# A hybrid mLSTM and sparse-attention block on eight Trainium2 cores: the round-robin merge of two instruction streams replaced by a list scheduler over the whole program

## The chip, the cores and the metric

The kernel runs as one program on all 8 cores of one Trainium2 chip. The metric is the device time of the slowest core in microseconds (us). Engines are called by the profile's names: PE (TensorE matmul), PEld (TensorE weight load), DVE (VectorE), ACT (ScalarE), POOL (GpSimd) and SP (SyncE, which issues most DMAs).

## What is computed

One decoder block over x of shape 4 x 8192 x 1024. Two token mixers run side by side on the same normed input: an mLSTM with 4 heads (a recurrence over chunks) and a sparse attention (NSA: a compressed, a selected and a sliding-window branch, 8 query heads in 2 key/value groups of head size 64). Their outputs are gated, projected, added to x and followed by a SwiGLU FFN and a last norm.

```python
proj = rms_norm(x, norm1_g) @ w_in + b_in
(m_qk, m_v, m_o, m_i, m_f, n_q, n_kv, n_g, gate_a, gate_b) = split(proj)
y_a = mlstm_branch(m_qk, m_v, m_o, m_i, m_f, ...)     # causal conv + silu on q, k; recurrence; norm per head
y_b = nsa_branch(n_q, n_g, n_kv, ...)                 # o = g0*o_cmp + g1*o_slc + g2*o_win
merged = sigmoid(gate_a) * (y_a @ w_branch_a) + sigmoid(gate_b) * (y_b @ w_branch_b)
x = x + merged @ w_out
h = rms_norm(x, norm2_g)
x = x + (silu(h @ w_ffn_gate) * (h @ w_ffn_up)) @ w_ffn_down
return rms_norm(x, norm_f_g)
```

In the selected branch each query block of 128 keeps 16 of the 128 key blocks of 64 tokens; the kernel computes all key tiles up to the diagonal and adds a large negative mask to those not selected.

## The kernel before

**Division of the work.** Two cores share one batch element. Both walk over all 8192 tokens in 32 groups g of two 128-token tiles (256 tokens), since both need the recurrence's state and all keys and values, but each core computes outputs for one tile of each group only (its own tile, index `ti = 1`). Weights are cast to bf16 in HBM first; phase one (L645) projects the keys and values to be compressed, a small MLP (L655 and following) compresses them, and then comes the main loop (L1116).

**The main loop** has for each group an attention part `A_part(g)` (L952) and a mixer part `B_part(g)` (L792), and for every four groups a `dense_tail` (L711) over the four own tiles (512 tokens: gates, branch and output projections, FFN, last norm).

- `B_part(g)` starts with `prep_x` (L619): transposes of the own tile of x, squares and norms, normed transposes into `hnT`, and the load of the next x by `load_x` (L614). Then come the input and forget gates from the small weight block, v, o and the values of the attention, a causal convolution over q and k in eight chunks (L890 to L906: five DVE operations, a tanh on ACT, one more on DVE), the new selected and window keys (`kslcT`, `kwinT`), and the mLSTM (L914 to L948: for both tiles and four heads a transpose of k, and for the own tile scores, output with its abs, reciprocal, copy, square, log and exponential; then the state update through a copy `dtmp` on ACT, scaled by `decbc`). Weights come through `wtile` (L605), DMAs on SP's queue into a ring of slots.
- `A_part(g)` has items of two halves, `A` (scores, mask, exponential) and `B` (value matmuls): the compressed branch, whose result selects the key blocks (`fin_cmp`, L964, a long DVE chain), five window key tiles, and 2g+2 key tiles of the selected branch (`att_pair`, L1036). For a key tile, two key/value groups (`gi` 0 and 1) sit in rows 0 to 63 and 64 to 127 of the array, so each score matmul (`kslcT`) and each mask matmul (`negselT`) uses 64 rows; the program writes the two of a kind one behind the other (L1055 to L1061). Item i+1's `A` is issued ahead of item i's `B`. At its end `fin_att` (L994) adds the branches into yb.
- `ytr_a(g)` (L697) and `ytr_b(g)` (L704) transpose the own tile's mixer outputs ya and yb for the tail; `nq_part(g)` (L784) makes the queries.

**What sets the order.** `Prog` records every operation with the buffers that it reads and writes. `Prog.op` gives each a semaphore token and works out its waits at the moment of recording, so the order in which operations are recorded is the order on each engine. `A_part(g)` and `B_part(g+1)` are captured as two lists and merged (L136) in proportion to their lengths, except where g is the last of four; there A, the tail and B(g+1) follow one another. PSUM has eight banks: 0 and 1 serve B, the transposes, queries and the tail in turn; 2, 3, 6 and 7 the scores of A; 4 and 5 its accumulators. Which bank an operation has is fixed when it is captured.

All matmuls are recorded by the helper `MM` (L355), transposes by `TR` (L358), ACT work by `ACT` (L367), DVE work by L373 to L387 and DMAs by L393, so these are the lines that rows of the trace show; buffers carved out of one arena all read `sb_arena`.

## Time and profile before

| | us |
|---|---|
| median of the two runs | 8799.7 |
| the two runs | 8747.34 and 8852.07 |
| the profiled execution | 8835.11 |
| its span (core 6, the slowest) | 8833.6 |
| spans of the eight cores | 8766.8 to 8833.6 |

The two runs differ by 1.2%, and the profiled execution lies between them. Its span is the time of the slowest core from first to last instruction; all rows are of that core. Busy time is only a share: stages with different limits follow one another, so the profile is read stage by stage, with the windows and the timeline.

### The profile page before, as it was taken

How to read it: one execution, taken by the hardware profiler on the slowest of the kernel's cores; microseconds unless marked ns; L12 is line 12 of the kernel's file. 1: busy time of each engine (PE TensorE's matmuls, PEld its weight loads, DVE VectorE, ACT ScalarE, POOL GpSimd, SP SyncE). 2: the span in 40 equal slices, each digit the busy share in tenths (PEclk: the TensorE clock that was granted, in tenths of full speed). 3: DMA queues.
4: the chain of work that ended last, by engine and by line, in shares of the span. 5: the costliest groups of instructions: out<-in, count | busy, mean ns of one | idle time of the engine just before them, and what ended most of it. 6: DMA issues, size and time to landing. Idle time of an engine off the chain costs nothing.

```text
span 8833.6 us, 107908 instructions; the slowest of 8 cores (8766.8 to 8833.6 us)
## 1 busy us (share of the span) xinstructions
PE 6104.6 (69%) x33581; PEld 2732.4 (31%) x33581; DVE 2550.4 (29%) x7216; ACT 3230.6 (37%) x6595; POOL 250.1 (3%) x414
## 2 busy tenths in 40 slices
PE   0055865585668576876777677857786778858877
PEld 0022122232333233333333333323332333323333
DVE  0000024323432334233322432323323332332323
ACT  0066022312341244214442445135532556135651
POOL 0100000000000000000000000000000000000000
PEclk9955556686667666766788668967797778967889
DMA  7521112222112121121112111221112111221102
GB/s 110 91 71 67 29 46 91 70 100 84 65 70 98 72 80 70 73 86 73 75 63 110 46 73 44 103 96 51 70 72 86 46 73 44 103 82 62 58 31 93
DMA packets 142173, 646.66 MB, mean 73 GB/s; under 512 B 13585, under 2 KB 51729, under 8 KB 82866
## 3 DMA queue, kind: packets, MB, share of 16 engines
q1 hardware_dynamic: 103058, 585.09, 18.3%
q0 software_dynamic: 38560, 54.67, 3.6%
q8 instruction: 288, 4.72, 0.2%
q14 instruction: 267, 2.19, 0.1%
HBM read 660.81 MB, written 54.66 MB: 81 GB/s over the span
## 4 chain that ended last, share of the span: by engine, by line
PE 55%; DVE 13%; ACT 12%; DMA 9%; issue 9%; DVEq 1%; ACTq 0%; SPq 0%; POOL 0%; POOLq 0%
PE ps_bank L355 51%; ACT sb_arena L367 9%; DVE sb_arena L381 5%; PE ps_bank L358 4%; DMA sb_arena<-winT 3%; DVE sb_arena L378 2%; DMA winT<-w_in 1%; DVE sb_arena L373 1%; DVE sb_arena L374 1%; DMA y<-sb_arena 1%; DMA sb_arena<-x 1%; ACT L367 1%; DVEq L184 1%; DMA wgT<-wg 1%; DMA wuT<-wu 1%
## 5 line engine op out<-in xcount | busy, mean ns | idle before, releaser
L355 PE MATMUL ps_bank<-sb_arena 128*128 128x512 bf16 (+4 forms) x14336 | 3457.7, 382 | 958.6 <-ACT sb_arena L367 268.9
L367 ACT ACTIVATE sb_arena<-ps_bank 128x512 bf16<-128x512 f32 (+2 forms) x2908 | 1554.6, 581 | 2035.3 <-PE ps_bank L355 1859.1
L355 PEld LDWEIGHTS ps_bank<-sb_arena 128*128 128x128 bf16 (+2 forms) x14336 | 1424.6, 110 | 2814.6 <-issue 2208.6
L358 PE MATMUL ps_bank<-sb_cf,sb_arena 128*128 128x128 f32 (+1 forms) x1856 | 540.7, 391 | 662.1 <-ACT sb_arena L367 523.7
L355 PE MATMUL ps_bank<-sb_vslc,sb_arena 128*128 128x65 bf16 x8448 | 812.2, 210 | 151.2 <-ACT sb_arena L367 121.5
L378 DVE TENSOR_TENSOR sb_arena<-sb_arena,ps_bank 128x512 f32<-128x512 f32 (+1 forms) x752 | 514.1, 687 | 1210.0 <-PE ps_bank L355 1184.0
L367 ACT ACTIVATE sb_arena<-sb_arena 128x256 f32<-128x256 f32 (+4 forms) x728 | 422.8, 589 | 992.3 <-DVE sb_halo L387 667.7
L355 PEld LDWEIGHTS ps_bank<-sb_vslc,sb_arena 128*128 128x128 bf16 x8448 | 573.4, 107 | 525.7 <-issue 453.3
L367 ACT ACTIVATE sb_arena<-ps_bank,sb_pvt 128x256 bf16<-128x256 f32 (+3 forms) x864 | 422.8, 489 | 804.9 <-PE ps_bank L355 537.4
L355 PE MATMUL ps_bank<-sb_negselT,sb_cb 64*128 64x512 bf16 x2112 | 619.1, 445 | 0.0
L381 DVE SCALAR_TENSOR_TENSOR sb_arena<-sb_arena,sb_pvt 128x256 f32<-128x256 f32 (+2 forms) x960 | 511.0, 537 | 335.1 <-ACT sb_arena L367 241.4
L355 PE MATMUL ps_bank<-sb_arena,sb_kslcT 64*128 64x512 bf16 x2112 | 597.6, 447 | 0.0
L358 PEld LDWEIGHTS ps_bank<-sb_cf,sb_arena 128*128 128x128 f32 (+1 forms) x1856 | 298.9, 196 | 903.9 <-issue 889.0
L355 PE MATMUL ps_bank<-sb_arena,sb_cf 128*128 128x512 f32 (+1 forms) x388 | 207.1, 670 | 387.6 <-DMA sb_arena<-gm 384.3
L367 ACT ACT_TABLE_LOAD x99 | 127.0, 1283 | 731.2 <-DMA sb_arena<-x 412.5
L387 POOL CAST sb_Cbf<-sb_stateF 128x257 bf16<-128x257 f32 x256 | 104.0, 406 | 5432.0 <-DVE sb_ktok L387 5034.1
L373 DVE TENSOR_SCALAR sb_rs<-ps_bank 128x2 f32<-128x2 f32 (+1 forms) x256 | 40.1, 157 | 663.4 <-PE ps_bank L355 635.0
L355 PEld LDWEIGHTS ps_bank<-sb_arena,sb_cf 128*128 128x128 f32 (+1 forms) x388 | 68.4, 208 | 513.1 <-issue 512.2
L381 DVE SCALAR_TENSOR_TENSOR sb_stateF<-sb_stateF,sb_decbc,sb_arena 128x257 f32<-128x257 f32 x256 | 124.3, 486 | 199.4 <-ACT sb_arena L367 199.3
L355 PEld LDWEIGHTS ps_bank<-sb_arena,sb_kslcT 64*128 64x128 bf16 x2112 | 128.4, 95 | 158.7 <-issue 69.8
L367 ACT ACTIVATE sb_arena<-ps_bank,sb_scT 128x256 bf16<-128x256 f32 x256 | 121.6, 475 | 152.7 <-PE ps_bank L355 139.4
L355 PE MATMUL ps_bank<-sb_arena,sb_ktok 128*128 128x257 bf16 x256 | 96.2, 376 | 109.6 <-DVE sb_ktok L387 90.9
(134 smaller groups left out, 3838.9 us busy)
## 6 DMA issues: line engine op xcount, KB each, us to landing
sb_arena<-winT SPq DMA_DIRECT2D x289, 1024.0 KB, 6.1
sb_arena<-x SPq DMA_DIRECT2D x128, 512.0 KB, 4.4
sb_arena<-wgT SPq DMA_DIRECT2D x40, 1024.0 KB, 6.4
sb_arena<-wuT SPq DMA_DIRECT2D x40, 1024.0 KB, 4.9
sb_arena<-wd2T SPq DMA_DIRECT2D x40, 1024.0 KB, 5.1
sb_arena<-winT SPq DMA_DIRECT2D x32, 576.0 KB, 6.6
sb_arena<-waT SPq DMA_DIRECT2D x16, 1024.0 KB, 4.8
sb_arena<-wbT SPq DMA_DIRECT2D x16, 1024.0 KB, 5.6
```

The lines of the kernel that those rows point to most:

```text
L184: e.wait_ge(sems[k], v)
L355: P.op("pe", lambda e: e.matmul(out, lhsT=lhsT, rhs=rhs, start=start, stop=stop, skip_group_check=skip), r, w)
L358: P.op("pe", lambda e: e.transpose(out, in_, ident), r, w)
L367: return e.activation(out=out, in_=in_, func=func, scale=scale, **kw)
L373: return e.tensor_scalar(out=out, in0=in0, scalar1=s1, scalar2=None, op0=op0)
L374: return e.tensor_scalar(out=out, in0=in0, scalar1=s1, scalar2=s2, op0=op0, op1=op1)
L378: P.op(eng, lambda e: e.tensor_tensor(out=out, in0=in0, in1=in1, op=op), r, w)
L381: P.op(eng, lambda e: e.scalar_tensor_tensor(out=out, in0=in0, scalar=scalar, in1=in1, op0=op0, op1=op1), r, w)
L387: P.op(eng, lambda e: e.tensor_copy(out=out, in_=in_), r, w)
```

## The change

From phase one on, everything is captured in one list. For the groups that were merged, the list has A(g), `ytr_a`, `ytr_b`, B(g+1) and `nq_part(g+1)` one behind the other; nothing is dealt together by hand. Then `Prog.schedule` puts the list in a new order and it is recorded in that order. The scheduler works out the true dependences from the buffers, keeps a window of the 160 first unscheduled operations, and issues each time the one that by its model can start first (at a tie the earlier in the window). The model has a cost for each operation by kind and size, a latency of 1.0 us between engines and 0.05 us on the same engine, and 1.3 us on ACT for a change of function table, which is charged but not used in the choice. Buffers and banks stay as they were captured.

```diff
-    def merge(a, b):
-        out = []
-        i = j = 0
-        while i < len(a) or j < len(b):
-            if j >= len(b) or (i < len(a) and i * len(b) <= j * len(a)):
-                out.append(a[i])
-                i += 1
+    def schedule(lst, W=160):
+        LAT = 1.0
...
+        window = list(range(min(W, n)))
+        nxt = len(window)
+        order = []
+        while window:
+            best = -1
+            bt = INF
+            for i in window:
+                e = eng_of[i]
+                t = eng_free.get(e, 0.0)
+                ok = True
+                for p in preds[i]:
+                    f = fin[p]
+                    if f is None:
+                        ok = False
+                        break
+                    f += LAT if eng_of[p] != e else 0.05
+                    if f > t:
+                        t = f
+                if ok and t < bt:
+                    bt = t
+                    best = i
+            o = lst[best]
+            kind, eng, cost, tag = o[0], o[1], o[6], o[7]
+            if kind == "dma":
+                eng_free[eng] = bt + 0.1
+                fin[best] = bt + cost
             else:
+                if eng == "act" and tag is not None and tag != cur_tab[0]:
+                    cost += 1.3
+                    cur_tab[0] = tag
+                fin[best] = bt + cost
+                eng_free[eng] = bt + cost
+            order.append(o)
+            window.remove(best)
+            if nxt < n:
+                window.append(nxt)
+                nxt += 1
+        return order
...
         def MM(out, lhsT, rhs, start=True, stop=True, r=(), w=(), skip=False):
+            n = int(np.prod(rhs.shape[1:]))
...
+                 cost=(0.06 if n <= 65 else 0.12 + 0.00028 * n))
...
         for g in range(NG):
             if g % OB != OB - 1:
+                A_part(g)
                 ytr_a(g)
-                la = P.capture(lambda: A_part(g))
-                lb = P.capture(lambda: B_part(g + 1))
-                P.replay(Prog.merge(la, lb))
+                ytr_b(g)
+                B_part(g + 1)
                 nq_part(g + 1)
-                ytr_b(g)
...
+        lst = P.cap
+        P.cap = None
+        P.replay(Prog.schedule(lst))
```

The other costs of the model: a transpose 0.19, ACT 0.25 + 0.0006 per element of a row, DVE 0.15 to 0.2 + 0.0005 to 0.0009 per element, a DMA 2.0 + bytes/250,000, all in us.

**How the order moves.** First the selected branch in the last attention that is merged with a mixer (A(30) with B(31)), on PE before. The banks 2, 3, 6 and 7 are scores, 4 and 5 value accumulators of A; bank 0 is B's.

```order
L355 MATMUL ps_bank2<-sb_arena,sb_kslcT 128x512
L355 MATMUL ps_bank0<-sb_arena 128x512
L355 MATMUL ps_bank3<-sb_arena,sb_kslcT 128x512
L355 MATMUL ps_bank2<-sb_negselT0,sb_cb 128x512
L355 MATMUL ps_bank3<-sb_negselT1,sb_cb 128x512
L355 MATMUL ps_bank0<-sb_arena 128x512 x2
L355 MATMUL ps_bank4<-sb_vslc,sb_arena 128x65 x2
L355 MATMUL ps_bank0<-sb_brow,sb_cb 128x512
L355 MATMUL ps_bank4<-sb_vslc,sb_arena 128x65 x2
L355 MATMUL ps_bank5<-sb_vslc,sb_arena 128x65 x4
```

The same branch on PE after, in the last attention, where the pattern is plainest (it is the same in A(30)):

```order
L414 MATMUL ps_bank2<-sb_arena,sb_kslcT 128x512
L414 MATMUL ps_bank4<-sb_vslc,sb_arena 128x65
L414 MATMUL ps_bank2<-sb_negselT0,sb_cb 128x512
L414 MATMUL ps_bank4<-sb_vslc,sb_arena 128x65
L414 MATMUL ps_bank6<-sb_arena,sb_kslcT 128x512
L414 MATMUL ps_bank4<-sb_vslc,sb_arena 128x65
L414 MATMUL ps_bank6<-sb_negselT0,sb_cb 128x512
L414 MATMUL ps_bank4<-sb_vslc,sb_arena 128x65
L414 MATMUL ps_bank5<-sb_vslc,sb_arena 128x65
L414 MATMUL ps_bank3<-sb_arena,sb_kslcT 128x512
L414 MATMUL ps_bank5<-sb_vslc,sb_arena 128x65
L414 MATMUL ps_bank3<-sb_negselT1,sb_cb 128x512
```

Before, the halves' two mask matmuls (`negselT0`, `negselT1`) are neighbours and B's matmuls stand between A's; after, all rows are of A, the scores and mask of one half (bank 2, then 6) come with a value matmul between each two, and the other half (bank 3) follows later.

The end of A(30) and the start of B(31), on PE after. The rows of L418 are transposes of f32 tiles, the first four those of yb, the others B's transposes of x; the 4x256 matmuls are B's gates.

```order
L414 MATMUL ps_bank4<-sb_vslc,sb_arena 128x65 x4
L414 MATMUL ps_bank5<-sb_vslc,sb_arena 128x65 x4
L418 MATMUL ps_bank0<-sb_cf,sb_arena 128x128 x9
L418 MATMUL ps_bank1<-sb_cf,sb_arena 128x128
L418 MATMUL ps_bank0<-sb_cf,sb_arena 128x128
L418 MATMUL ps_bank1<-sb_cf,sb_arena 128x128 x2
L418 MATMUL ps_bank0<-sb_cf,sb_arena 128x128 x2
L418 MATMUL ps_bank1<-sb_cf,sb_arena 128x128 x2
L418 MATMUL ps_bank0<-sb_cf,sb_arena 128x128 x2
L418 MATMUL ps_bank1<-sb_cf,sb_arena 128x128 x2
L418 MATMUL ps_bank0<-sb_cf,sb_arena 128x128 x2
L414 MATMUL ps_bank1<-sb_arena 4x256
```

Before, B's rows stood among A's from its first item on, as in the first piece; now its first gate matmul comes behind A's last value matmul.

ACT in the mLSTM of one group, before: `decbc` rows are the state copies `dtmp`, `scT` the abs, `t1s` with 128x256 the output's copy, `junk` its square.

```order
L367 ACTIVATE sb_arena<-ps_bank0,sb_decbc 128x257 x4
L367 ACTIVATE sb_t1s0<-ps_bank1,sb_scT 128x1
L367 ACTIVATE sb_arena<-ps_bank1,sb_t1s0 128x256
L367 ACTIVATE sb_junk,sb_ssq0<-sb_arena 128x256
L367 ACTIVATE sb_t1s0<-sb_ssq0 128x1
L367 ACTIVATE sb_t1s0<-sb_t1s0 128x1
L367 ACTIVATE sb_arena<-ps_bank0,sb_decbc 128x257
```

The same after:

```order
L427 ACTIVATE sb_arena<-ps_bank0,sb_decbc 128x257 x5
L427 ACTIVATE sb_t1s0<-ps_bank1,sb_scT 128x1
L427 ACTIVATE sb_arena<-ps_bank1,sb_t1s0 128x256
L427 ACTIVATE sb_junk,sb_ssq0<-sb_arena 128x256
L427 ACTIVATE sb_t1s0<-sb_ssq0 128x1
L427 ACTIVATE sb_t1s0<-sb_t1s0 128x1
L427 ACTIVATE sb_arena<-ps_bank0,sb_decbc 128x257
```

The fifth state copy, of the first head with an output, has moved ahead of that head's abs, and so has each following one.

The queue of SP at the start of one group, before (x are the next inputs, winT the mixer's weights, 128x2304 its small block), and then after:

```order
L393 DMA sb_arena<-wd2T 128x2048
L393 DMA sb_arena<-x 128x1024 x2
L393 DMA sb_arena<-winT 128x2304
L393 DMA sb_arena<-winT 128x4096 x8
L393 DMA sb_arena<-x 128x1024 x2
```

```order
L456 DMA sb_arena<-wd2T 128x2048
L456 DMA sb_arena<-winT 128x2304
L456 DMA sb_arena<-winT 128x4096 x4
L456 DMA sb_arena<-x 128x1024 x2
L456 DMA sb_arena<-winT 128x4096 x4
```

The small block and four large ones have moved ahead of the x loads.

## Rows read from the trace of the kernel before

**Rows 1.** Busy time of each engine over the span, its share, and instructions.

```profile
PE 6104.6 (69%) x33581; PEld 2732.4 (31%) x33581; DVE 2550.4 (29%) x7216; ACT 3230.6 (37%) x6595; POOL 250.1 (3%) x414
```

**Rows 2.** Windows, merged stretches: length, busy time by engine, PEclk, DMA share, GB/s.

```profile
1311.90:1717.10 405.20, 233.64 (x1206) 116.32 (x1205) 171.11 (x584) 134.66 (x313) 9.75 (x24) 0.60 0.24 85
...
7890.10:8440.40 550.30, 452.44 (x3356) 212.46 (x3355) 178.35 (x584) 322.70 (x675) 9.76 (x24) 0.77 0.17 62
sum 3796.60, PE 2813.25 PEld 1342.74 DVE 1406.28 ACT 1840.21 POOL 78.05; mean PE 351.66 PEld 167.84 DVE 175.78 ACT 230.03 POOL 9.76
```

**Rows 3.** Windows, the eight attention parts that stand alone.

```profile
1717.10:1753.60 36.50, 18.68 (x172) 8.57 (x172) 14.85 (x57) 15.64 (x29) 0.00 (x0) 0.72 0.09 30
...
8440.40:8548.20 107.80, 85.35 (x874) 39.06 (x874) 14.88 (x57) 77.60 (x148) 0.00 (x0) 0.85 0.03 11
sum 582.20, PE 420.66 PEld 191.58 DVE 118.81 ACT 375.15 POOL 0.00; mean PE 52.58 PEld 23.95 DVE 14.85 ACT 46.89 POOL 0.00
```

**Rows 4.** Windows, mixer parts that stand alone with their queries.

```profile
4804.00:4924.80 120.80, 58.60 (x295) 32.15 (x295) 41.65 (x129) 36.12 (x88) 3.78 (x9) 0.57 0.23 88
...
sum 978.10, PE 468.78 PEld 254.70 DVE 335.92 ACT 289.01 POOL 29.70; mean PE 58.60 PEld 31.84 DVE 41.99 ACT 36.13 POOL 3.71
```

**Rows 5.** Timeline, selected branch in A(31): start, us, engine, line, operation, [idle before].

```profile
8498.87 9.45 ACT L367 ACTIVATE sb_arena<-ps_bank 128x512 bf16<-128x512 f32 x17
...
8501.53 0.39 PE L355 MATMUL ps_bank<-sb_arena,sb_kslcT 64*128 64x512 bf16 x2
...
8501.76 0.38 PE L355 MATMUL ps_bank<-sb_negselT,sb_cb 64*128 64x512 bf16 x2
...
8502.07 0.51 PE L355 MATMUL ps_bank<-sb_vslc,sb_arena 128*128 128x65 bf16 x8
...
8502.51 0.39 PE L355 MATMUL ps_bank<-sb_arena,sb_kslcT 64*128 64x512 bf16 x2
```

**Rows 6.** Timeline, the end of A(15), yb's transposes and the tail's first squares.

```profile
4528.65 0.28 PE L355 MATMUL ps_bank<-sb_vslc,sb_arena 128*128 128x65 bf16 x4 [0.21 <-ACT sb_arena L367]
...
4532.16 0.63 PE L358 MATMUL ps_bank<-sb_cf,sb_arena 128*128 128x128 f32 x4 [2.78 <-DVE sb_arena L378]
...
4532.76 9.46 PE L355 MATMUL ps_bank<-sb_arena,sb_cf 128*128 128x512 f32 x16
```

**Rows 7.** Timeline, B(16): SP's weight issues behind x, and the first gate matmuls.

```profile
4818.23 2.42 SPq L393 DMA_DIRECT2D sb_arena<-winT  x5
...
4824.84 3.57 PE L355 MATMUL ps_bank<-sb_arena 128*4 128x256 bf16 x16 [7.39 <-DMA sb_arena<-winT]
```

**Rows 8.** Costliest groups: mask matmuls, ACT table loads (busy us, mean ns, idle before).

```profile
L355 PE MATMUL ps_bank<-sb_negselT,sb_cb 64*128 64x512 bf16 x2112 | 619.1, 445 | 0.0
...
L367 ACT ACT_TABLE_LOAD x99 | 127.0, 1283 | 731.2 <-DMA sb_arena<-x 412.5
```

**Rows 9.** Timeline, two lone 64-row matmuls in a merged stretch (g=8), full clock.

```profile
3148.62 0.39 PE L355 MATMUL ps_bank<-sb_arena,sb_kslcT 64*128 64x512 bf16 x1
...
3149.15 0.39 PE L355 MATMUL ps_bank<-sb_negselT,sb_cb 64*128 64x512 bf16 x1
```

**Rows 10.** Timeline, a lone 64-row matmul at half clock (g=18).

```profile
5292.66 0.61 PE L355 MATMUL ps_bank<-sb_arena,sb_kslcT 64*128 64x512 bf16 x1
```

**Rows 11.** Window around rows 9; the 1.00 is PEclk.

```profile
3146.00:3152.00 6.00, 6.00 (x44) 2.80 (x43) 4.03 (x11) 2.48 (x5) 0.00 (x0) 1.00 0.00 0
```

**Rows 12.** Timeline, convolution of B(16): the DVE operation behind a tanh.

```profile
4877.59 0.43 DVE L381 SCALAR_TENSOR_TENSOR sb_arena<-sb_arena 128x256 bf16<-128x256 f32 x1 [0.69 <-ACT sb_arena L367]
```

**Rows 13.** Timeline, mLSTM of B(16): output matmul, square, state copy, next output matmul.

```profile
4906.14 0.38 PE L355 MATMUL ps_bank<-sb_arena,sb_stm 128*128 128x257 bf16 x1 [0.72 <-DVE sb_stm L378]
...
4908.65 0.42 ACT L367 ACTIVATE sb_junk<-sb_arena 128x256 bf16<-128x256 f32 x1
...
4909.65 0.46 ACT L367 ACTIVATE sb_arena<-ps_bank,sb_decbc 128x257 f32<-128x257 f32 x1
...
4911.25 0.38 PE L355 MATMUL ps_bank<-sb_arena,sb_stm 128*128 128x257 bf16 x1 [0.73 <-DVE sb_stm L378]
```

More of the change, by code:

```diff
@@ L128, in replay @@
     def replay(self, lst):
-        for kind, eng, fn, reads, writes, sembuf in lst:
+        for kind, eng, fn, reads, writes, sembuf, cost, tag in lst:
             if kind == "op":
@@ L135, in merge @@
     @staticmethod
-    def merge(a, b):
-        out = []
-        i = j = 0
-        while i < len(a) or j < len(b):
-            if j >= len(b) or (i < len(a) and i * len(b) <= j * len(a)):
-                out.append(a[i])
-                i += 1
-            else:
-                out.append(b[j])
-                j += 1
-        return out
-    def op(self, eng, fn, reads=(), writes=()):
+    def schedule(lst, W=160):
+        LAT = 1.0
+        n = len(lst)
+        lastw = {}
+        readers = {}
+        preds = [None] * n
+        for i, o in enumerate(lst):
+            rb = _flat(o[3])
+            wb = _flat(o[4])
+            ps = set()
+            for bf in rb:
+                w = lastw.get(id(bf))
+                if w is not None:
+                    ps.add(w)
+            for bf in wb:
+                w = lastw.get(id(bf))
+                if w is not None:
+                    ps.add(w)
+                ps.update(readers.get(id(bf), ()))
+            for bf in rb:
+                readers.setdefault(id(bf), []).append(i)
+            for bf in wb:
+                lastw[id(bf)] = i
+                readers[id(bf)] = []
+            ps.discard(i)
+            preds[i] = tuple(ps)
+        eng_of = [o[1] for o in lst]
+        fin = [None] * n
+        eng_free = {}
+        cur_tab = [None]
+        window = list(range(min(W, n)))
+        nxt = len(window)
+        order = []
+        INF = float("inf")
+        while window:
[21 more added lines that the diff above has]
+                fin[best] = bt + cost
+            else:
+                if eng == "act" and tag is not None and tag != cur_tab[0]:
[9 more added lines that the diff above has]
+        return order
@@ L149, in op @@
+    def op(self, eng, fn, reads=(), writes=(), cost=0.3, tag=None):
         if self.cap is not None:
-            self.cap.append(("op", eng, fn, reads, writes, None))
+            self.cap.append(("op", eng, fn, reads, writes, None, cost, tag))
             return
@@ L354, in MM @@
         def MM(out, lhsT, rhs, start=True, stop=True, r=(), w=(), skip=False):
-            P.op("pe", lambda e: e.matmul(out, lhsT=lhsT, rhs=rhs, start=start, stop=stop, skip_group_check=skip), r, w)
+            n = int(np.prod(rhs.shape[1:]))
+            P.op("pe", lambda e: e.matmul(out, lhsT=lhsT, rhs=rhs, start=start, stop=stop, skip_group_check=skip), r, w,
+                 cost=(0.06 if n <= 65 else 0.12 + 0.00028 * n))
         def TR(out, in_, ident, r=(), w=()):
-            P.op("pe", lambda e: e.transpose(out, in_, ident), r, w)
+            P.op("pe", lambda e: e.transpose(out, in_, ident), r, w, cost=0.19)
         def ACT(out, in_, func, r=(), w=(), scale=1.0, bias=None, accum=None):
@@ L367, in f @@
                 return e.activation(out=out, in_=in_, func=func, scale=scale, **kw)
-            P.op("act", f, r, w)
+            P.op("act", f, r, w, cost=0.25 + 0.0006 * int(np.prod(out.shape[1:])),
+                 tag={AF.Ln: "ln", AF.Tanh: "tanh", AF.Silu: "silu", AF.Sigmoid: "sig"}.get(func))
         def TS(eng, out, in0, s1, s2, op0, op1=None, r=(), w=()):
@@ L386, in CP @@
             else:
-                P.op(eng, lambda e: e.tensor_copy(out=out, in_=in_), r, w)
+                P.op(eng, lambda e: e.tensor_copy(out=out, in_=in_), r, w, cost=0.15 + 0.0005 * int(np.prod(out.shape[1:])))
         def MS(eng, ap, val, w=()):
@@ L392, in DMA @@
         def DMA(eng, out, in_, r, w, sem):
-            P.dma(eng, lambda e: e.dma_start(out=out, in_=in_), r, w, sem)
+            nb = int(np.prod(out.shape)) * (2 if out.dtype == BF16 else 4)
+            P.dma(eng, lambda e: e.dma_start(out=out, in_=in_), r, w, sem, cost=2.0 + nb / 250e3)
         def dram_tb(name):
```

12 lines of the change are left out of this document (7 added, 5 removed).

## The prediction, made before the changed kernel had run

> **What bounds the kernel now.** I read the page's busy shares first, then the windows of the three kinds of mixer stretch, then the timeline inside each. No engine is full: TensorE (PE) is busy 69% of the span, ACT 37% [rows 1]. So order and waits decide, stage by stage. The profiled execution took 8835 us for a span of 8834; the two runs have a median of 8800, 35 less. All sums below are made against 8835.
>
> A merged stretch holds three pairs of attention A(g) and mixer B(g+1), dealt into one another. The eight of them last 3797 us for 24 pairs, from 405 for the first to 550 for the last [rows 2]. Every fourth A and every fourth B stand alone. The eight lone A take 582 us, 36.5 for g=3 up to 107.8 for g=31 [rows 3]: 72.8 on average, at g=17, and (107.8-36.5)/28 = 2.55 more per group. The eight lone B take 978 us, 122.3 each; there PE is busy 59 and DVE 42 of 121, at a granted clock of 0.57 [rows 4]. B is a chain of latencies, and dealing A into it is what hides A.
>
> Inside a lone A, one step over a key tile of the selected branch (two score matmuls, two mask matmuls, eight value matmuls, two exponentials) is bound by ACT: 17 exponentials stand without a gap in 9.45 us, 0.556 each, 1.11 per step. PE keeps pace because the two score matmuls, which use 64 rows each, start together (one row "x2"; the masks come 0.23 us later, the values 0.31 after those) [rows 5].
>
> **Part 1: the cover is lost.** The new planner sees 160 unscheduled operations in the order of the program. That order is now A(g) whole and then B(g+1). A late A has over a thousand operations, so B enters the window only at its end, and there its transposes wait for a bank that the transposes of yb, which close A, hold. Counted over the printed order, B(29)'s 254 matmuls were dealt over 1051 matmul positions before; now only five stand before A(28)'s last. Worked out as lone stretches: A at the mean g of the 24 pairs, 15, is 72.8-2x2.55 = 67.7; B is 122.3; between the start of an A's last value matmuls (4528.7) and the end of yb's transposes (4532.8) lie 4 [rows 6]. 24 x (67.7+122.3+4) = 4656, against 3797: +859. The start of B (transposes of the own tile, squares and norms of x) can still run in A's tail. From the start of a lone B (4804.0, rows 4) to the issue of its weights (4818.2, rows 7) are 14 us; about half of that stands before the normed transposes, and yb's transposes block half of this, so I take 4 off each of 24: -96 (bounds 0 and 24 x 7 = -170).
>
> **Part 2: the 64-row pairs are torn apart.** The planner's cost has no term for two half-array matmuls that run together. In the printed order both score matmuls of one half now stand with value matmuls between all of them. Counted over the program (4224 score and mask matmuls of the selected branch, 2112 masks among them [rows 8]): 3449 stood next to their other half before, 18 do now, and 4008 stand alone between 128-row matmuls. The trace has such lone ones where B was dealt in at full clock: from one lone 64-row matmul to the next, with one 256-column matmul between, are 0.53 us [rows 9]. The 256 columns by themselves are half of the 0.23 that a pair of 512 takes in rows 5, 0.11; that leaves 0.42 for a lone one, 0.23 its columns and 0.2 two changes between 64 and 128 rows. A value matmul (65 columns) is 65/512 x 0.23 = 0.03; the eight in rows 5 take 0.44 with one such change and a short wait in it. A step then costs PE 4 x 0.42 + 8 x 0.03 = 1.9 us, more than ACT's 1.11, so PE becomes the bound: +0.79 per step. There are 2112/2 = 1056 steps: +834. Below, it is nothing, if waits already hide it. Above, at half clock, where a lone one's row lasts 0.61 against 0.39 [rows 10], a step is 4 x (0.42+0.22) + 8 x 0.05 = 3.0: +2000. I take the value at full clock, since PE is then never idle in these steps, and where PE was densest the granted clock was 1.00 [rows 11].
>
> The rows show the pairs starting together and about 0.1 us lost at each change between 64 and 128 rows. The Trainium skill, "TensorEngine Tiling (Array Packing)", Key Properties, says the same in general, that tiles execute in parallel and that changing the tiling mode drains TensorE, but gives no price for the drain. By its doubling alone a step would cost PE 4 x 0.23 + 8 x 0.03 = 1.16, about ACT's time, and this part would be +50; with the change that the rows price it is +834. That is why this rule speaks against the change.
>
> **Part 3: B itself gets shorter.** Four pieces, for each of 32.
> - Weights. SP issued the next x loads, which wait for the last reader of x, ahead of B's first weights; PE then waits 7.39 us, of which 6.6 lie between issue and first use [rows 7]. In the new SP order the small weight block and four more stand ahead of x: -6.6 (bounds 0 and -7.4).
> - Convolution. DVE waits 0.69 us for each tanh, with eight chunks [rows 12]; now the next chunk's first operations stand in that gap: 8 x 0.6 = -4.8.
> - mLSTM. A head's cycle is 5.1 us (4906.14 to 4911.25). The state copy (0.46, at 4909.65), which frees a bank for the next head's scores, stands behind the square of the output (4908.65) and its log and exponential [rows 13]. In the new ACT order it stands ahead of them, and ahead of the abs too: the scores come 1.4 us earlier, the abs some 0.5 later. Four heads x 0.9 = 3.6, and 1.4 for the four state-only heads: -5 (bounds -2 and -10).
> - Against it: the planner puts two accumulations on the only two banks in lockstep, so both evacuations come at once. Some 12 such pairs at 0.3 us, a guess at half an evacuation's 0.48 with its signals: +4 (bounds 0 and +9).
>
> Sum -12.4, x 32 = -397. Bounds for B as a whole: 90 us to 125.
>
> **Part 4: the dense tail.** Its eight sums of squares (PE row of 9.46 us for 16 passes [rows 6]) can now be dealt into the A before it; PE must still do them, in an A that is now bound by PE: -7 each, -56. Counting switches in the new ACT order by the functions that reloaded before gives 115 table loads for 99, 1.28 each [rows 8]: +20. -36 in all. In phase one and in the compression the order changes little: the waits there are on one x buffer. 0, within 30 either way.
>
> **Sum.** 859 - 96 + 834 - 397 - 36 = +1164. 8835 + 1164 = 9999; against the median of the runs, 35 lower, about 9960 us.
>
> **The rivals.**
> - *Torn pairs cost nothing*: ACT's 1.11 per step hides them. For it: rows 5 show PE waiting for ACT in a lone A. Against it: the lone ones in rows 9 cost their full time, back to back. 9960-834 = 9130.
> - *Low clock in the torn steps*: fewer columns pass in each microsecond of PE. For it: merged stretches were granted 0.60 to 0.77 [rows 2]. Against it: 1.00 in the dense one [rows 11]. With half of the 1056 steps at 3.0 instead of 1.9: +580, 10,540; all of them, over 11,000. The Trainium skill, "TensorE: Matmul & The Clock Gate", has activity of PE release the throttle, which by itself would favour the full clock here.
> - *B stays as long as it was*: the planner's latency of 1.0 us between engines, against waits of 0.7 for a tanh and its signals in rows 12, makes an order that saves nothing net: +397, 10,360.
> - *The other side*: lookahead makes B dense. Its place is the convolution and the mLSTM chain, its price that B falls from 122 toward its PE time of 59 [rows 4]. All else as above, it decides where 32 B save 1164+397 = 1561, 49 each, at a B of 73; at 60 the time is 9960+397-32x62 = 8370. Against it: the two banks keep their old order, so no chain can start before the one that holds its bank.
>
> **How the numbers follow.** The forecast 0.62 (own range 9550 to 10,300); torn pairs free 0.11; low clock 0.11; B not shorter 0.12; other side 0.04. The range 9400 to 10,600 leaves out the free pairs and the other side below and the worst clock above, together less than 2 in 10. A difference of about 2% is what a measurement of this kernel can tell from none. Faster by over 2%: 0.03, most of the other side; within: 0.03, the rest of it and free pairs with a short B; slower: 0.94.
>
> **What would show it.** After: the timeline of the last A shows score and mask rows "x1", 0.3 to 0.4 us apart, and ACT with gaps between exponentials; a last A near 160 us instead of 108; each A ending before B's first gate matmul; a B near 110 us, its PE wait for winT gone, its convolution chunks about 3.6 us apart and its heads about 4.2. Wrong if the last A stays under 125 (pairs free), if steps take 3 us at a clock near 0.5, or if A and B still overlap for more than some 10 us per group.

## The result and the profile after

The changed kernel took 10,765 us (median of 11 runs, 10,701 to 10,811) against 8832 us for the kernel before (10 runs). The ratio is 1.220, with a 95% interval of 1.215 to 1.226: 1933 us slower. The forecast was slower by about 1130 us, to 9960, with a range up to 10,600. The sign was right, the size and the range were not. In some executions, whatever the kernel, the cores of one die (0 to 3 or 4 to 7) are granted a lower clock and take longer; the experiments' times are medians of the executions without that, with their number, and the stage sums of pairs_kept, whose profile has it, are of a core on the other die.

The profiled execution took 10,826 us. Busy time of the engines over its span (core 5), to be held against [rows 1]:

```profile
PE 8128.2 (75%) x33581; PEld 3238.5 (30%) x33581; DVE 2491.9 (23%) x7216; ACT 3390.3 (31%) x6611; POOL 249.5 (2%) x414
```

PE has the same 33,581 instructions and 2024 us more busy time, about as much as the kernel lost. An engine that does the same work in more time ran it at a lower clock or lost something inside the work. The windows by stage say where; first those from A(g) to the lone A behind it (formerly the merged stretches), the last of them and the sum of all eight, then the lone A, the lone B (seven, without the first), and the tails:

```profile
9347.20:10294.00 946.80, 788.88 (x3363) 304.26 (x3364) 171.26 (x585) 349.48 (x675) 9.70 (x24) 0.55 0.09 32
sum 5371.70, PE 4175.20 PEld 1705.74 DVE 1376.86 ACT 1946.19 POOL 77.59; mean PE 521.90 PEld 213.22 DVE 172.11 ACT 243.27 POOL 9.70
...
10294.00:10519.90 225.90, 221.32 (x891) 76.93 (x892) 15.20 (x60) 91.04 (x154) 0.00 (x0) 0.52 0.02 5
sum 1080.80, PE 1048.56 PEld 369.54 DVE 119.08 ACT 446.78 POOL 0.00; mean PE 131.07 PEld 46.19 DVE 14.89 ACT 55.85 POOL 0.00
...
sum 705.50, PE 414.48 PEld 214.56 DVE 282.99 ACT 224.50 POOL 26.32; mean PE 59.21 PEld 30.65 DVE 40.43 ACT 32.07 POOL 3.76
...
sum 2390.80, PE 1910.65 PEld 735.52 DVE 662.25 ACT 422.61 POOL 93.89; mean PE 238.83 PEld 91.94 DVE 82.78 ACT 52.83 POOL 11.74
```

The same two sums of the kernel before: its seven lone B without the first, and its tails.

```profile
sum 852.00, PE 411.93 PEld 223.61 DVE 291.41 ACT 252.19 POOL 26.45; mean PE 58.85 PEld 31.94 DVE 41.63 ACT 36.03 POOL 3.78
...
sum 2279.20, PE 1883.29 PEld 758.48 DVE 682.77 ACT 412.12 POOL 93.90; mean PE 235.41 PEld 94.81 DVE 85.35 ACT 51.52 POOL 11.74
```

| stage | before | after | difference |
|---|---|---|---|
| up to the first A | 1312 | 1264 | -48 |
| 24 pairs of A and B | 3797 [rows 2] | 5372 | +1575 |
| 8 lone A | 582 [rows 3] | 1081 | +499 |
| 7 lone B | 852 | 706 | -146 |
| 8 tails | 2279 | 2391 | +112 |

Lone A got nearly twice as long though no cover could be lost there: the last is 226 us instead of 107.8, its PE busy 221 of them at a granted clock of 0.52, where [rows 3] has 85 at 0.85. Its timeline, to be held against [rows 5]:

```profile
10450.76 0.60 PE L414 MATMUL ps_bank<-sb_negselT,sb_cb 64*128 64x512 bf16 x1
...
10451.30 0.24 PE L414 MATMUL ps_bank<-sb_vslc,sb_arena 128*128 128x65 bf16 x1
...
10451.47 0.60 PE L414 MATMUL ps_bank<-sb_arena,sb_kslcT 64*128 64x512 bf16 x1
10451.52 0.60 ACT L427 ACTIVATE sb_arena<-ps_bank 128x512 bf16<-128x512 f32 x1 [0.70 <-PE ps_bank L414]
...
10452.01 0.24 PE L414 MATMUL ps_bank<-sb_vslc,sb_arena 128*128 128x65 bf16 x1
...
10452.18 0.60 PE L414 MATMUL ps_bank<-sb_negselT,sb_cb 64*128 64x512 bf16 x1
```

Every 64-row matmul stands alone ("x1"), the next one starts 0.71 us later with one value matmul between (10450.76 to 10451.47), and ACT waits 0.70 us for PE. Their rows last 0.60, the mark of the lower clock level (0.61 in [rows 10], 0.39 in [rows 9]). Four of them and the other values make (225.9-107.8)/64 = 1.85 us more for each of 64 key tiles, by this estimate 2.96 in all.

In B(16) the weights' wait is gone: the gate matmuls wait 0.77 us for ACT and no longer 7.39 for a DMA [rows 7], and the x loads are issued just ahead of them. Two convolution chunks take 6.58 us between their tanhs (5198.40 to 5204.98), and heads are 5.16 apart, where [rows 13] has 5.11:

```profile
5152.36 0.81 SPq L456 DMA_DIRECT2D sb_arena<-x  x2
...
5153.26 3.57 PE L414 MATMUL ps_bank<-sb_arena 128*4 128x256 bf16 x16 [0.77 <-ACT sb_arena L427]
...
5198.40 0.42 ACT L427 ACTIVATE sb_arena<-sb_arena 128x256 f32<-128x256 f32 x1 [2.53 <-DVE sb_arena L442]
...
5204.98 0.42 ACT L427 ACTIVATE sb_arena<-sb_arena 128x256 f32<-128x256 f32 x1 [2.54 <-DVE sb_arena L442]
...
5229.07 0.38 PE L414 MATMUL ps_bank<-sb_arena,sb_stm 128*128 128x257 bf16 x1 [1.65 <-DVE sb_ktok L449]
...
5234.23 0.38 PE L414 MATMUL ps_bank<-sb_arena,sb_stm 128*128 128x257 bf16 x1 [1.65 <-DVE sb_ktok L449]
```

### The profile page after: what moved, and what is told of

It reads as the page before. It is cut to its first block, busy times and chain, and to the rows that moved or that the text cites. A ratio compares the mean times of both kernels' runs of the same rounds, so it can differ in the third digit from the quotient of the medians.

```text
span 10824.2 us, 109130 instructions; the slowest of 8 cores (10725.2 to 10824.2 us)
## 1 busy us (share of the span) xinstructions
PE 8128.2 (75%) x33581; PEld 3238.5 (30%) x33581; DVE 2491.9 (23%) x7216; ACT 3390.3 (31%) x6611; POOL 249.5 (2%) x414
## 4 chain that ended last, share of the span: by engine, by line
PE 62%; DVE 13%; ACT 9%; issue 9%; DMA 6%; DVEq 1%; POOL 0%; ACTq 0%; SPq 0%; POOLq 0%
PE ps_bank L414 58%; ACT sb_arena L427 7%; DVE sb_arena L442 4%; PE ps_bank L418 3%; DVE sb_arena L439 3%; DVE sb_arena L434 1%; DMA winT<-w_in 1%; ACT L427 1%; DVE sb_arena L435 1%; DMA sb_arena<-x 1%; ACT sb_t1s L427 1%; DMA y<-sb_arena 1%; DMA sb_arena<-wbT 1%; DVE sb_arena L449 1%; DVEq L242 1%
## 5 line engine op out<-in xcount | busy, mean ns | idle before, releaser
L414 PE MATMUL ps_bank<-sb_arena 128*128 128x512 bf16 (+4 forms) x14336 | 3359.5, 396 | 993.2 <-DVE sb_arena L434 347.5
L427 ACT ACTIVATE sb_arena<-ps_bank 128x512 bf16<-128x512 f32 (+2 forms) x2908 | 1664.5, 583 | 3498.1 <-PE ps_bank L414 3139.4
L414 PE MATMUL ps_bank<-sb_arena,sb_kslcT 64*128 64x512 bf16 x2112 | 1267.4, 600 | 0.9 <-ACT sb_arena L427 0.9
L414 PE MATMUL ps_bank<-sb_negselT,sb_cb 64*128 64x512 bf16 x2112 | 1265.2, 602 | 0.0
L414 PE MATMUL ps_bank<-sb_vslc,sb_arena 128*128 128x65 bf16 x8448 | 1210.1, 240 | 8.2 <-ACT sb_arena L427 5.9
L414 PEld LDWEIGHTS ps_bank<-sb_vslc,sb_arena 128*128 128x128 bf16 x8448 | 654.3, 118 | 1706.6 <-issue 1704.5
L418 PE MATMUL ps_bank<-sb_cf,sb_arena 128*128 128x128 f32 (+1 forms) x1856 | 539.6, 411 | 661.2 <-ACT sb_arena L427 518.0
L449 DVE COPY sb_arena<-ps_bank 128x128 f32<-128x128 f32 (+1 forms) x160 | 50.5, 364 | 2722.2 <-PE ps_bank L414 2571.0
L418 PEld LDWEIGHTS ps_bank<-sb_cf,sb_arena 128*128 128x128 f32 (+1 forms) x1856 | 287.7, 206 | 905.0 <-issue 904.5
L418 PE MATMUL ps_bank<-sb_cb,sb_arena 128*128 128x128 bf16 x512 | 117.1, 288 | 268.3 <-ACT sb_arena L427 162.4
L414 PEld LDWEIGHTS ps_bank<-sb_arena,sb_kslcT 64*128 64x128 bf16 x2112 | 212.3, 101 | 210.9 <-issue 53.1
L414 PEld LDWEIGHTS ps_bank<-sb_negselT,sb_cb 64*128 64x128 bf16 x2112 | 213.3, 101 | 135.6 <-issue 6.6
```

Of the source, the lines that this page charges most:

```text
L414: P.op("pe", lambda e: e.matmul(out, lhsT=lhsT, rhs=rhs, start=start, stop=stop, skip_group_check=skip), r, w, cost=(0.06 if n <= 65 else ...
L418: P.op("pe", lambda e: e.transpose(out, in_, ident), r, w, cost=0.19)
L427: return e.activation(out=out, in_=in_, func=func, scale=scale, **kw)
L449: P.op(eng, lambda e: e.tensor_copy(out=out, in_=in_), r, w, cost=0.15 + 0.0005 * int(np.prod(out.shape[1:])))
```

## The experiments

"Changed" is the kernel after the change; stage sums are made over the same stages as above. The times of before beside them are from the same chip as the experiment.

**Pairs kept.** In the changed kernel, the score and mask matmuls of a key tile become one unit for the planner (`units` joins neighbours in the list with the same tag and adds their costs, reads and writes; a unit is ready when all its members are).

```diff
                 def A():
+                    unit[0] = ("u", jq, br, kt)
                     bsl = [atp.next(), atp.next()]
...
+                    unit[0] = None
                     pts = []
...
-        P.replay(Prog.schedule(lst))
+        P.replay(Prog.flatten(Prog.schedule(Prog.units(lst))))
```

> The changed kernel with one edit: the score and mask matmuls of one key tile (both halves, window and selected branch) are one unit that the planner can't take apart. Theory T (torn 64-row pairs, which also run at the lower clock level, made attention long): the 32 attention parts fall from 3954 us to about 2210, the last from 226 to about 110 with a granted clock of 0.8 or more, the tails from 2391 back to about 2280; in all 10,765 - 1744 - 111 = about 8,910 (8,800 to 9,050). Rival R (attention is slow because it lost its cover: alone, it waits and is granted the lower clock, whatever the order of its matmuls): the last attention stays over 180 us and the total over 10,000.

Measured: 9166 us (1 run; all six lie between 9136 and 9230) against 8804 (2 runs). The window of the last A and the sum of the 24 pairs on core 2 (span 9031), and two rows of the last A's timeline on core 5:

```profile
8622.90:8741.60 118.70, 97.23 (x901) 45.11 (x902) 16.39 (x59) 84.48 (x156) 0.00 (x0) 0.91 0.03 10
...
sum 4178.30, PE 2687.01 PEld 1319.02 DVE 1374.26 ACT 1860.32 POOL 78.13; mean PE 335.88 PEld 164.88 DVE 171.78 ACT 232.54 POOL 9.77
```

```profile
8757.65 0.39 PE L442 MATMUL ps_bank<-sb_arena,sb_kslcT 64*128 64x512 bf16 x2
8757.88 0.38 PE L442 MATMUL ps_bank<-sb_negselT,sb_cb 64*128 64x512 bf16 x2
```

1599 of the 1933 us are gone by this one edit. The last A is 119 us at 0.91, the pairs run together again, and R falls. The lone A sum is 627 us and the 24 pairs 4178: tearing cost 454 + 1193 = 1647, 1.56 us for each of 1056 steps. What is left of the pairs, 4178 against 3797, is the lost cover less the shorter B. The total is outside the expected 8,800 to 9,050. Core 2 took 9031 us, 121 over 8910: the 32 attention parts take 2299 instead of 2210 (the last 119 instead of 110: the planner bunches two key tiles, and ACT waits 0.5 to 0.6 us between the bunches), the tails 2249 instead of 2280, and the changed kernel's profile, with which this compares, is itself 60 over its median. The other 135 up to the 9166 have no profile of their own.

**The kernel before, torn.** Only the order inside A is changed: the next item's matmuls go one half after the other, with a value matmul behind each.

```diff
+                        for gi in range(2):
+                            for m in range(n2):
+                                seq.append(pa[2 * m + gi])
+                                seq.append(pb_.pop(0))
+                            seq.append((ea, eb)[gi])
+                            seq += [pb_.pop(0) for _ in range(4 - n2)]
```

> The kernel before, merge and all, with one edit: in the selected branch the matmuls of the next key tile's scores and masks are issued one half after the other with one value matmul between each two, as the planner does. T: a step costs PE 3.0 us at the lower clock instead of 1.1; the last attention, which is alone, goes from 108 to about 220 us; the merged stretches have some 980 us of idle PE to take part of the 2000; total 10,200 to 10,800. R: cover and clock of the merged stretches stay as they are, and ACT hides the rest: under 9,300.

Measured: 10,279 us (2 runs) against 8804, inside T's range. The last A and the sum of the merged stretches:

```profile
9720.90:9951.10 230.20, 212.54 (x873) 71.21 (x873) 15.14 (x58) 87.16 (x148) 0.00 (x0) 0.51 0.01 5
...
sum 4747.00, PE 4023.91 PEld 1600.95 DVE 1424.05 ACT 1911.22 POOL 77.61; mean PE 502.99 PEld 200.12 DVE 178.01 ACT 238.90 POOL 9.70
```

With the old merge and all of B's cover, tearing alone makes the kernel 1475 us slower, with the last A at a clock of 0.51. So neither the new planner nor the lost cover is needed for it.

**The torn order with 128 rows.** In the changed kernel, each score and mask matmul of the selected branch takes all 128 rows. Each bank then gets the sum of both groups' scores: the split between the groups is left out. The mask tiles' other half is filled with zeros, so each mask stays its own group's.

```diff
+        for gi in range(2):
+            MS("pool", negselT[gi].t[:, :], 0.0, [negselT[gi]])
...
-                            MM(out4(bsl[gi]), kslcT.t[pb:pb + 64, kt * 128:(kt + 1) * 128], rhs_q(pb, c0), True, False, [kslc_b[kt], nqT], [bsl[gi]])
+                            MM(out4(bsl[gi]), kslcT.t[:, kt * 128:(kt + 1) * 128], nqT.t[:, :, :], True, False, [kslc_b[kt], nqT], [bsl[gi]])
...
-                            MM(out4(bsl[gi]), cb.t[pb:pb + 64, B_W + (kt % 32) * 128:B_W + (kt % 32 + 1) * 128],
-                               bc4(negselT[gi].t[pb:pb + 64, q64 * 128:(q64 + 1) * 128]), False, kt != jq, [cb, negselT[gi]], [bsl[gi]])
+                            MM(out4(bsl[gi]), cb.t[:, B_W + (kt % 32) * 128:B_W + (kt % 32 + 1) * 128],
+                               bc4(negselT[gi].t[:, q64 * 128:(q64 + 1) * 128]), False, kt != jq, [cb, negselT[gi]], [bsl[gi]])
```

> The changed kernel with its torn order, but each score and mask matmul of the selected branch takes all 128 rows (both key/value groups are summed, which leaves out the split between the groups; number of matmuls, columns and order are the same). T, if the half-filled array is what lowers the clock and costs the changes: a step costs PE 4 x 0.23 + 0.24 = 1.2 us, granted clock near 1.0 in the attention, the last attention about 115 us, total 8,950 to 9,100. Rival S (the scattered order itself, value matmuls of 65 columns between long ones, is slow and slow-clocked whatever the rows): steps stay near 3 us at half clock, total near 10,700. Between them: steps of 2.2 at the lower clock without the changes, total near 9,900.

Measured: 8946 us (1 run) against 8804. The last A's window, and two rows of the timeline in it:

```profile
8525.30:8624.90 99.60, 94.77 (x864) 51.84 (x878) 14.08 (x57) 80.50 (x152) 0.00 (x0) 0.90 0.03 12
```

```profile
8550.01 0.38 PE L414 MATMUL ps_bank<-sb_arena,sb_kslcT 128*128 128x512 bf16 x1
...
8550.25 0.38 PE L414 MATMUL ps_bank<-sb_negselT,sb_cb 128*128 128x512 bf16 x1
```

The same scattered order, the same number of matmuls and columns, and the last A takes 100 us at 0.90. A long matmul and a value matmul now start 0.24 us apart together (8550.01 to 8550.25) instead of 0.71. S falls: it is the 64 rows, not the scatter. The last A is even shorter than the 107.8 of [rows 3].

**Halves apart, fewer changes.** The kernel before; score and mask of one half, four values, then the other half and four values.

```diff
+                        for gi in range(2):
+                            seq += [pa[2 * m + gi] for m in range(n2)]
+                            seq.append((ea, eb)[gi])
+                            seq += [pb_.pop(0) for _ in range(4)]
```

> The kernel before with one edit, as before_torn, but with the cuts elsewhere: the score and mask matmul of one half, then four value matmuls, then those of the other half and four value matmuls. The halves can't run together, and there are two changes between 64 and 128 rows per half tile pair instead of four. Last attention 108 us in the kernel before, 230 in before_torn (3.0 us a step). If losing the concurrency is nearly all: 4 x 0.44 + 8 x 0.055 = 2.2 at the lower clock plus four changes 0.4 = 2.6, about 200 us. If the number of changes decides: 1.2 at full clock plus 0.4 = 1.6, about 145 us. If one after the other but uninterrupted is enough for the pair to overlap: 1.1, 110 us.

Measured: 9555 us (1 run) against 8811 (3 runs). The last A's window and a piece of its timeline:

```profile
9068.70:9268.00 199.30, 182.29 (x873) 55.20 (x873) 15.14 (x58) 87.12 (x148) 0.00 (x0) 0.53 0.02 6
```

```profile
9171.16 0.61 PE L355 MATMUL ps_bank<-sb_arena,sb_kslcT 64*128 64x512 bf16 x1
9171.56 0.63 PE L355 MATMUL ps_bank<-sb_negselT,sb_cb 64*128 64x512 bf16 x1
9172.12 0.40 PE L355 MATMUL ps_bank<-sb_vslc,sb_arena 128*128 128x65 bf16 x4
9172.46 0.60 PE L355 MATMUL ps_bank<-sb_arena,sb_kslcT 64*128 64x512 bf16 x1
```

199 us, the 200 of the first case. The score takes 0.40 and the mask with its change 0.56; half a step is 1.30 (9171.16 to 9172.46). Halving the changes saved 31 of 230 us; 92 over [rows 3] remain with the halves alone at the lower clock. What halves alone would cost at the full clock no run shows, so these 92 are not split between the lost concurrency and the clock.

**The pieces by which B got shorter**, each alone in the kernel before. In `weights_first` the call of `load_x` stands behind the blocks of v and o. In `copy_ahead` the state matmul and its copy stand ahead of the abs. In `conv_pipelined` the last DVE operation of a chunk is issued in the next chunk:

```diff
-            prep_x(g, g + 1 if g + 1 < NG else None, (g % OB) * 128)
+            prep_x(g, None, (g % OB) * 128)
...
+            if g + 1 < NG:
+                load_x(g + 1)
```

```diff
                       t1 = t1s[par]
...
+                      ACT(dtmp[par].t, b4.t[:, 0:257], AF.Copy, [b4, decbc], [dtmp[par]], scale=dcol)
                       ACT(t1.t[:, 0:1], b3.t[:, 256:257], AF.Abs, [b3, scT], [t1], scale=eq_h)
```

```diff
                     TS("dve", cv.t, pr.t[:, 0:GT], pcol(R_CW + c), pcol(R_CB + c), ALU.mult, ALU.add, [pr, pvt], [cv])
+                    if late:
+                        late.pop()()
```

> The kernel before with one edit: in the mixer the loads of the next x are issued behind the small weight block and the four blocks of v and o, as SP has them after the change. Prediction's term: the lone mixer falls by 6.6 us from 122 (to 115.5), total by up to 32 x 6.6 = 210. Rival: a DMA is waited for all the same, for the transfer then starts behind the tail's last weights: 0 to 2 us.

> The kernel before with one edit: for the own tile's four heads the state matmul and its copy on ACT stand ahead of the abs. Prediction's term: -3.6 us per lone mixer (122 to 118), total -115. Rival: the abs that now waits for the copy costs what the bank gains: 0. Rival on the far side: the bank was all, -1.4 a head, -5.6.

> The kernel before with one edit: the last DVE operation of a convolution chunk, which waits for its tanh, stands behind the first three of the next chunk. Prediction's term: -4.8 us per lone mixer (122 to 117.5), total -150. Rival: the chunk's accumulation on PE is what paces the convolution: 0.

Measured, against 8811 for before (3 runs, 8771 to 8835): weights first 8633 us (2 runs), ratio 0.980 (0.969 to 0.992); copy ahead 8949 (2 runs), 1.016 (1.007 to 1.025); conv pipelined 8676 (1 run), 1.5% less, which one run can't settle. Lone B, sum of seven, of the first two kernels:

```profile
sum 808.00, PE 416.25 PEld 223.85 DVE 291.33 ACT 252.10 POOL 26.32; mean PE 59.46 PEld 31.98 DVE 41.62 ACT 36.01 POOL 3.76
```

```profile
sum 869.30, PE 417.92 PEld 223.79 DVE 290.02 ACT 251.90 POOL 26.32; mean PE 59.70 PEld 31.97 DVE 41.43 ACT 35.99 POOL 3.76
```

852 to 808 is -6.3 us per B: the weights' term, as expected. 852 to 869 is +2.5 (+1.4 by the means of all eight cores): the copy's term has the wrong sign. Its total says less: 53 of the 117 us that its profiled execution took longer are in the tails, which the edit doesn't touch. The timeline of one head in copy_ahead:

```profile
4981.53 0.37 PE L355 MATMUL ps_bank<-sb_arena,sb_stm 128*128 128x257 bf16 x1 [3.42 <-DVE sb_stm L378]
...
4982.43 0.48 ACT L367 ACTIVATE sb_arena<-ps_bank,sb_decbc 128x257 f32<-128x257 f32 x1 [2.37 <-PE ps_bank L355]
4982.81 0.25 ACT L367 ACTIVATE sb_t1s<-ps_bank,sb_scT 128x1 f32<-128x1 f32 x1
```

The abs comes 1.28 us behind the output matmul (4981.53 to 4982.81), where it was 0.68 in the kernel before (from 4906.14, [rows 13], to the row below), and the bank gives nothing back: heads came 6.15 us apart instead of 5.58 (mean over the gaps between the abs of one group, seven lone B).

```profile
4906.82 0.26 ACT L367 ACTIVATE sb_t1s<-ps_bank,sb_scT 128x1 f32<-128x1 f32 x1 [1.82 <-PE ps_bank L355]
```

In the convolution of conv_pipelined, the first DVE operations of two chunks:

```profile
4689.20 0.48 DVE L373 TENSOR_SCALAR sb_arena<-ps_bank,sb_pvt 128x256 f32<-128x256 f32 x1
...
4692.36 0.48 DVE L373 TENSOR_SCALAR sb_arena<-ps_bank,sb_pvt 128x256 f32<-128x256 f32 x1
```

3.16 us a chunk, where the mean of before is 4.17 (between tanhs, seven lone B): -1.0 for each, not -0.6. Its seven lone B take 803 us, -6.9 each for 4.8 forecast.

**The cover: window or bank.** Three kernels on top of pairs_kept: pairs_wide has the first edit below, pairs_yb_last the second, pairs_both has both.

```diff
-    def schedule(lst, W=160):
+    def schedule(lst, W=1200):
...
                 A_part(g)
                 ytr_a(g)
-                ytr_b(g)
                 B_part(g + 1)
                 nq_part(g + 1)
+                ytr_b(g)
```

> pairs_kept with the planner's window at 1200 operations instead of 160, so that all of B(g+1) is in view while a late A(g) is planned. If the window is what lost the cover: about 8,350 to 8,500, as merged_pairs. If the bank that the transposes of yb hold is (B's first bank comes after it in the fixed order of the banks): as pairs_kept, about 9,000 to 9,150. In the planned order no value matmul of the selected branch stands behind B's first gate matmul, which speaks for the bank.

> pairs_kept with ytr_b(g) captured behind B(g+1) and nq_part(g+1) instead of ahead of them, window 160. Window theory: no change from pairs_kept but for the small groups, whose attention fits in 160 operations: 9,000 to 9,150. Bank theory alone: 8,400 to 8,600. In the planned order the first two groups' B start early, the later ones' don't.

> pairs_kept with both: window 1200 and ytr_b behind B. In the planned order all value matmuls of the selected branch of A(g) stand behind B(g+1)'s first gates. Cover back: 8,250 to 8,500, as merged_pairs (142 us a merged pair). Rival: the planner, which takes whatever can start first, runs B's and A's chains at the pace of its model (1.0 us latency) and not the chip's, B is done early and A's rest stands alone at the end: 8,600 to 8,900.

Measured: the window alone 9206 us (1 run), `ytr_b` last alone 8725 (1 run), both 8190 (4 runs, below the expected 8,250), ratio to before 0.934 (0.927 to 0.942). Sums of the 24 pairs, in this order:

```profile
sum 4138.40, PE 2620.72 PEld 1307.38 DVE 1368.84 ACT 1861.80 POOL 77.59; mean PE 327.59 PEld 163.42 DVE 171.10 ACT 232.72 POOL 9.70
```

```profile
sum 3862.80, PE 2560.04 PEld 1280.84 DVE 1365.82 ACT 1833.45 POOL 77.59; mean PE 320.00 PEld 160.10 DVE 170.73 ACT 229.18 POOL 9.70
```

```profile
sum 3284.80, PE 2374.09 PEld 1216.81 DVE 1355.08 ACT 1817.90 POOL 77.78; mean PE 296.76 PEld 152.10 DVE 169.38 ACT 227.24 POOL 9.72
```

With the window alone next to nothing comes back (4138 for 4178): B's first transposes stand behind yb's in the fixed sequence of the two banks, and yb is A's last result. With the bank free but a small window, 315 us come back of the pairs' 4178, 13 a pair: B's start runs beside A's end. Neither theory had that; both expected all or nothing. With both, 893 come back, and the pairs are 512 us below the old merge's 3797, since B is shorter in itself and more of it runs beside A. How much each gives was not separated.

**The old merge as the planner's input.** Pairs kept, and the list for those groups is `Prog.merge(la, lb)` with `ytr_b` behind, window 160.

> The changed kernel with pairs kept as in pairs_kept, and the list that the planner gets for the merged groups is the old round-robin merge of attention and mixer instead of one behind the other. T with the cover: a merged pair took 158 us before, the mixer is about 12 to 19 us shorter now, so some 143 per pair; total about 8832 - 24 x 15 - 7 x 19 - 48 = 8,290 (8,200 to 8,450). Rival U (the two banks of the mixer are what bounds a merged pair, and no order shortens it): 158 per pair stay, 8,650. Rival V (the planner undoes the merge by pulling the attention forward): as pairs_kept, about 8,900.

Measured: 8283 us (2 runs), against 8804. The sum of the pairs is between the last two:

```profile
sum 3396.90, PE 2796.22 PEld 1366.65 DVE 1366.52 ACT 1825.60 POOL 77.61; mean PE 349.53 PEld 170.83 DVE 170.81 ACT 228.20 POOL 9.70
```

It is 141.5 us a pair where 143 were expected: the gain of a shorter B and the old cover add up. U and V fall.

**The planner's latency.** pairs_both with `LAT = 0.2` for `LAT = 1.0`.

> pairs_both (pairs as units, window 1200, ytr_b behind B; 8,190 us) with the planner's latency between engines at 0.2 us instead of 1.0. If the model's latency shapes the order for the worse, the lone attention (147 us for the last in pairs_both against 108 before, with the next key tiles' pairs bunched two by two) returns toward 108 and the total falls to about 7,900 to 8,100. Rival: the longer latency is what makes the planner look ahead and put B's operations early; with 0.2 it issues them when they are barely ready and A and B wait for one another more: 8,250 to 8,500. No effect: 8,150 to 8,230.

Measured: 8590 us (3 runs), ratio 0.977 (0.967 to 0.987), 400 over pairs_both and above every time that was expected. The last A of pairs_both, and that of this kernel with the sum of its pairs:

```profile
7749.40:7896.50 147.10, 131.03 (x902) 53.24 (x902) 20.32 (x67) 84.49 (x154) 0.00 (x0) 0.59 0.03 8
```

```profile
8165.30:8285.20 119.90, 97.97 (x902) 44.89 (x902) 19.02 (x67) 84.61 (x154) 0.00 (x0) 0.96 0.03 10
...
sum 3549.70, PE 2554.61 PEld 1270.91 DVE 1302.03 ACT 1823.37 POOL 77.62; mean PE 319.33 PEld 158.86 DVE 162.75 ACT 227.92 POOL 9.70
```

The last A returns to 120 us, but the pairs lose 265 and the tails 135 (2212 to 2347). A larger assumed latency makes the planner leave more room between an operation and its user. That this room is what helps was argued and not separated from the other effects of the number.

## Why the prediction was wrong in size

- **What bounds, and lone A by ACT:** right. Pairs kept gives the old pace back but for the bunching.
- **Part 1, cover lost, +859 - 96:** right. Pairs kept has 4178 in the pairs; with the shorter B of part 3 taken off (24 x 12.4) the terms give 3797 + 763 - 298 = 4262. The two causes named, the window and yb's bank, were both real, and pairs_wide, pairs_yb_last and pairs_both separate them.
- **Part 2, pairs torn, +834:** this is the step that failed. What it names (lost concurrency, changes between 64 and 128 rows) was right, and its price half of the true one: 1647 us by the difference of the changed kernel and pairs_kept. The step that was wrong is "I take the value at full clock, since PE is then never idle in these steps". Every torn lone A but the first ran at 0.52 to 0.55, and a step costs about 2.96 us in the last, which is the 3.0 that stood there as the upper bound; steps of 3 us at a clock near 0.5 were its own sign of being wrong. The 1.00 of [rows 11] came from a stretch in which B's 128-row matmuls stood between the lone ones; it was read as what density gives. torn_128_rows speaks for full rows instead: the same order, 0.90 with 128 rows. The rival "low clock in the torn steps" was the true case, and it was given 0.11. The trace of before had a row that matched: the compression's 64-row matmuls, four stretches of 59 us with PE busy throughout, were granted 0.50. Each starts 0.92 us after the one before it, over twice the 0.40 of a score in halves_apart at the same level, and why stays open; but half rows kept PE busy there without the full clock.

```profile
924.77 58.78 PE L355 MATMUL ps_bank<-sb_arena 64*128 64x511 bf16 x64
...
925.00:984.00 59.00, 58.56 (x64) 7.61 (x62) 0.16 (x1) 2.26 (x3) 0.00 (x0) 0.50 0.00 0
```

- **The rule on the clock:** the Trainium skill, "TensorE: Matmul & The Clock Gate", Part 1, has activity release the throttle, and the prediction took busy PE as activity. The trace has PE busy for 221.3 of 225.9 us at 0.52, so by busy time the rule doesn't hold here.
- **The rule on tiles:** the Trainium skill, "TensorEngine Tiling (Array Packing)", Key Properties, has different tiles execute in parallel. The traces agree: 1.11 us a step with pairs that start together, 2.6 in halves_apart, where they can't. The lower clock is in the 2.6 too.
- **Part 3, B shorter by 12.4:** right in sign, too small. Lone B went from 121.7 to 100.8, -20.9. Weights: -6.6 forecast, -6.3 measured alone. The prediction had no term for the rest of B's start: from its first transpose to its first gate matmul are 21.5 us before, 14.3 in weights_first and 10.1 in the changed kernel (means of seven), where the squares and norms of x no longer stand in it. Convolution: -4.8 forecast; 4.17 to 3.14 us a chunk in the changed kernel, -8 for eight. mLSTM: -5 forecast; the copy by itself costs 0.57 a head. In the changed kernel heads came 5.07 apart and not 5.58, by other moves than the one named. Lockstep: +4 forecast; from the first gate copy to the end of v and o it is 30.1 before and 31.2 after, so +1. In the pairs a B takes 104 from A's last matmul to the next A, where 109.9 was forecast.
- **Part 4, tail -36:** wrong in sign, +112. The clock record of some tails holds a stretch at 0.81, that of others none. Without one, 36 tails of the eight cores before took 273.9 us on average (270 to 276) and 28 in the changed kernel 282.2 (276 to 286); two of them are below. So the new order costs 8 a tail, 66 in all, where 4.5 less was forecast; why it does stayed open. The other 46 are the 0.81: three of the tails of before have it and six of the changed kernel's.

```profile
4528.90:4804.00 275.10, 224.92 (x910) 92.11 (x906) 85.26 (x129) 51.60 (x80) 11.74 (x11) 0.92 0.24 88
...
2669.20:2951.80 282.60, 218.67 (x888) 87.52 (x888) 82.88 (x126) 53.53 (x81) 11.74 (x11) 0.92 0.29 103
```

- **Up to the first A:** -48, where 12 were counted as B's and 0 for the rest. The first B starts 28 us earlier (1185.8 to 1157.6), and 20 are its own.
- **The sum:** tearing 1647 for 834, +813. Cover and B: pairs_kept has +382 in the pairs, +45 in the lone A and -146 in the lone B, together +281 for 379 forecast, -98. Tails +148, up to the first A -36. Together +827, and 9999 + 827 = 10,826, the profiled execution's time. So the tearing missed by almost as much as the whole, and the other misses nearly cancel.

## What to carry to other kernels

Two matmuls that fill half of the array each are one instruction for a planner: tie them together, or the kernel pays for the lost concurrency and for the clock. When operations are reordered across a shared buffer, look first at the order in which the buffer is handed out; here a larger window gave next to nothing until the bank of yb's transposes came last, and then both, with the pairs kept, ended 6.6% below the hand-made merge. A bound in a sum that is reached by the other level of the clock is a case of its own, and needs a row that matches the instruction's form, not only its density.

## What the runs showed of the hardware

Matmuls of 64 rows that run alone, with nothing or only 65-column ones between, had the lower level of the clock (1.2 of 2.4 GHz) almost throughout: the last five lone A of the changed kernel, before_torn and halves_apart were granted 0.51 to 0.55, though PE was busy for 91 to 98% of the last. The same held for the compression of the kernel before, where no 128-row matmul stood between (0.50, PE busy 58.6 of 59.0 us). The same order with 128 rows was granted 0.81 to 0.92 from the second lone A on. Whole pairs had 0.86 to 0.92 in the last four lone A of pairs_kept and merged_pairs, but not everywhere: the last A of pairs_both has its pairs whole and ran at 0.59 (0.57 to 0.59 over the same stretch on six of the other seven cores, 0.85 on one), that of short_latency at 0.96. So whole pairs are no guarantee of the upper level; alone, half rows never had it for long. What decides between 0.59 and 0.92 with whole pairs stayed open.
